# One layer of a gated token mixer and a grouped mixture of experts: the order of work from the last attention heads to the output product is changed

### Which function is being tuned?

```python
def hybrid_mixer(x, ...):                      # x: 256 tokens x 1024
    proj = x @ w_in                            # split into the inputs of three branches
    ...
    y_a = gated_rms_norm(o_a, dn_z, dn_norm_w) # branch 0: gated delta rule, 4 heads
    y_b = stick_breaking_attention(sb_q, sb_k, sb_v)   # branch 1: 8 heads of 64
    xc = causal_depthwise_conv(lru_x, lru_conv_w) + lru_conv_b
    y_c = jax.nn.gelu(lru_y) * rg_lru(xc, ...) # branch 2: a = exp(log_a), b = sqrt(1 - a*a) * (i * x),
                                               #           h_t = a_t h_(t-1) + b_t
    gates = jax.nn.sigmoid(x @ w_merge + b_merge).reshape(B, T, 3, D)
    merged = (gates[:, :, 0] * (y_a @ w_up_dn) + gates[:, :, 1] * (y_b @ w_up_sb)
              + gates[:, :, 2] * (y_c @ w_up_lru))
    return merged @ w_out

def reference(x, ...):
    mix = hybrid_mixer(x, ...)
    x = layer_norm(DEEPNORM_ALPHA * x + mix, ln1_g, ln1_b)
    ffn = grouped_moe(x, w_router, b_router, moe_w1, moe_w3, moe_w2)   # 16 experts, 2 a token
    return layer_norm(DEEPNORM_ALPHA * x + ffn, ln2_g, ln2_b)
```

### What was edited?

- The first upward product stands inside the heads' loop, ahead of the last two heads' value products. The upward products use three pairs of PSUM banks (0-1, 2-3, 4-5), not two, and the output product uses banks 6, 7, 0, 1. Product `i` waits for merge `i - 3`, not `i - 2`.
- ScalarE makes the two exponentials of the third branch at the end of the loop's last turn with a head. Its Tanh, the high part of unit UP0+2 and Sqrt come ahead of the copy of the second branch's result; the first gate's sigmoid comes behind it.
- ScalarE copies the high part of the third branch's result and of both halves of `merged` (VectorE did). The copies of `merged` stand behind the high parts of all four output units. The fourth unit's high part has memory of its own.
- VectorE makes the low part of output unit OUT0+1 (GpSimd did). Its merges stand at other places.
- The places of the experts' halves are in another order, and some are loaded at other points.

```diff
-        out_hi = [... (qk_at, tmp_at, y_at, dn_at)]
+        out_hi = [... (qk_at, tmp_at, y_at, dn_at + 6 * 4096)]
...
+        def up_banks(i):
+            return 2 * (i % 3), 2 * (i % 3) + 1
+        MIX = (6, 7, 0, 1)
+        X1T = (4, 5, 6, 7)
...
 # loads (SyncE)
                 if n == OUT0:
                     sp.wait_ge(S["yc_ready"], 1)
                     load_half(2)
-                    load_half(3)
                 if n == OUT0 + 2:
                     sp.wait_ge(S["merged_ready"], 4)
-                    load_half(4)
+                    load_half(3)
             sp.wait_ge(S["up_psum"], N_UPS)
-            for k in (5, 6, 7):
+            for k in (4, 5, 6):
                 load_half(k)
             sp.wait_ge(S["merged_ready"], N_UPS)
+            load_half(7)
             load_half(8)
+            sp.wait_ge(S["merged_split"], 2)
             load_half(9)
...
 # GpSimd
             for n in range(UP0 + 2, N_DENSE):
-                split_lo(n)
+                if n != OUT0 + 1:
+                    split_lo(n)
...
 # ScalarE
+                if k == SB_H - 1:
+                    act.wait_ge(S["lru_log_a"], 1)
+                    step(nc.scalar.activation(far, lrf, ACT.Exp, scale=2.0))
+                    step(nc.scalar.activation(flat(la), lrf, ACT.Exp))
...
+            step(nc.scalar.activation(lq, lrf, ACT.Tanh), "lru_a")
+            split_hi(UP0 + 2)
+            act.wait_ge(S["lru_var"], 1)
+            step(nc.scalar.activation(far, far, ACT.Sqrt, scale=-1.0), "lru_b")
             for b in range(2):
                 act.wait_ge(S["yb_psum"], 1)
                 step(nc.scalar.activation(flat(y_hi[1][...]), bank(6 + b), ACT.Copy), "yb_ready")
-            act.wait_ge(S["lru_log_a"], 1)
-            step(nc.scalar.activation(far, lrf, ACT.Exp, scale=2.0))
-            step(nc.scalar.activation(flat(la), lrf, ACT.Exp))
-            step(nc.scalar.activation(lq, lrf, ACT.Tanh), "lru_a")
             gate_sigmoid(0)
-            split_hi(UP0 + 2)
-            act.wait_ge(S["lru_var"], 1)
-            step(nc.scalar.activation(far, far, ACT.Sqrt, scale=-1.0), "lru_b")
             split_hi(UP0 + 3)
             gate_sigmoid(1)
             split_hi(UP0 + 4)
+            act.wait_ge(S["yc_ready"], 1)
+            step(nc.scalar.activation(flat(y_hi[2]), flat(yT[:, 2]), ACT.Copy), "yc_hi")
             gate_sigmoid(2)
             split_hi(UP0 + 5)
-            act.wait_ge(S["y_split"], 3)
-            split_hi(OUT0)
-            split_hi(OUT0 + 1)
-            act.wait_ge(S["up_psum"], N_UPS)
-            split_hi(OUT0 + 2)
-            act.wait_ge(S["merged_split"], 2)
-            split_hi(OUT0 + 3)
+            for n in range(OUT0, N_DENSE):
+                split_hi(n)
+            for half in range(2):
+                act.wait_ge(S["merged_ready"], N_UPS - 1 + half)
+                part = slice(half * 1024, (half + 1) * 1024)
+                step(nc.scalar.activation(flat(xh[:])[:, part], flat(merged)[:, part], ACT.Copy),
+                     "merged_hi")
...
 # TensorE
+            def up_product_dense(i):
+                n = i // 2
+                pe.wait_ge(S["y_split"], n + 1)
+                if i == 0:
+                    pe.wait_ge(S["unit_read"], N_ALL - CONV_UNITS)
+                elif i >= 3:
+                    pe.wait_ge(S["merged_ready"], i - 2)
+                ub = [bank(up_banks(i)[j // 2])[:, (j % 2) * T:(j % 2 + 1) * T] for j in range(4)]
+                up_cols = [P * j for j in range(4)]
+                hi_products(UP0 + i, ub, up_cols, 4, y_hi[n], y_lo[:, n], range(4))
+                lo_products(UP0 + i, ub, up_cols, 4, y_hi[n], range(4)).then_inc(S["up_psum"], 1)
...                                                    # in the heads' loop
+                if k == SB_H:
+                    up_product_dense(0)
                 if k >= 2:
                     h = k - 2
...
-            for i in range(N_UPS):
-                ...
-                if i >= 2:
-                    pe.wait_ge(S["merged_ready"], i - 1)
+            for i in range(1, N_UPS):
+                up_product_dense(i)
...
 # VectorE
+            dve.wait_ge(S["lru_a"], 1)
+            step(stt(far, far, 1.0, lq, ALU.add, ALU.mult), "lru_var")
...
+            dve.wait_ge(S["lru_b"], 1)
+            step(tt(flat(li), flat(li), far, ALU.mult))
+            for b in range(2):                         # as before, now here
+                dve.wait_ge(S["yb_ready"], b + 1)
+                ...
             for c in range(LRU_CH):
                 last = nc.vector.tensor_tensor_scan(lr[:, c, :], la[:, c, :], li[:, c, :], 0.0, ...)
+                if c == 1:
+                    merge(0)
             ...
             step(tt(flat(yT[:, 2]), flat(lr), flat(raw["ly"]), ALU.mult), "yc_ready")
-            split_y(2)
-            for i in range(2, N_UPS):
-                merge(i)
-                if i >= N_UPS - 2:
-                    half = slice((i % 2) * 1024, (i % 2 + 1) * 1024)
-                    step(copy(flat(xh[:])[:, half], flat(merged)[:, half]))
-                    step(tt(flat(xl[:])[:, half], ...), "merged_split")
+            merge(1)
+            dve.wait_ge(S["yc_hi"], 1)
+            step(tt(flat(y_lo[:, 2]), flat(yT[:, 2]), flat(y_hi[2]).bitcast(F32), ALU.subtract), "y_split")
+            merge(2)
+            merge(3)
+            dve.wait_ge(S["hi_ready"], OUT0 + 2)
+            tt(w_lo[:, (OUT0 + 1) % RAW_SLOTS, :], raw_unit(OUT0 + 1), hi_place(OUT0 + 1).bitcast(F32),
+               ALU.subtract).then_inc(S["lo_out1"], 1)
+            for half in range(2):
+                merge(N_UPS - 2 + half)
+                part = slice(half * 1024, (half + 1) * 1024)
+                dve.wait_ge(S["merged_hi"], half + 1)
+                step(tt(flat(xl[:])[:, part], flat(merged)[:, part], flat(xh[:])[:, part].bitcast(F32),
+                        ALU.subtract), "merged_split")
```

More of the change, by code:

```diff
@@ L152, in hybrid_layer @@
         w_bd = tmp4[:, 3, :].rearrange("p (n c o) -> p n c o", n=2, c=LRU_CH)
-        out_hi = [again(f"out_hi_{n}", [P, UNIT], at)[:] for n, at in enumerate((qk_at, tmp_at, y_at, dn_at))]
+        out_hi = [again(f"out_hi_{n}", [P, UNIT], at)[:] for n, at in enumerate((qk_at, tmp_at, y_at, dn_at + 6 * 4096))]
         small = sb("small", [P, 512])
@@ L258, in hybrid_layer @@
         S = {n: sem(n) for n in """x_in_0 x_in_1 rows_in small_in bd_in bd_zeroed ln_in ln2_in out_stored consts
-            xT_psum rows_psum ident_ready xh_ready xl_ready hi_ready lo_first lo_ready ba_hi_ready ba_split
+            xT_psum rows_psum ident_ready xh_ready xl_ready hi_ready lo_first lo_ready lo_out1 ba_hi_ready ba_split
             cols_ready ba_psum ba_copied ba_tok
@@ L266, in hybrid_layer @@
             z_psum z_log z_sp z_masked r_psum r_min att_ready yb_psum yb_ready
-            xc_ready lru_gate lru_log_a lru_a lru_var lru_b gelu_ready yc_ready gates_ready
-            up_psum merged_ready merged_split mix_psum ln_var ln_rstd x1_ready x1T_psum x1T_ready x1T_last rt_psum sm_in sm_exp mask_ready pos_psum rounds_ready
+            xc_ready lru_gate lru_log_a lru_a lru_var lru_b gelu_ready yc_ready yc_hi gates_ready
+            up_psum merged_ready merged_hi merged_split mix_psum ln_var ln_rstd x1_ready x1T_psum x1T_ready x1T_last rt_psum sm_in sm_exp mask_ready pos_psum rounds_ready
             pick_ready pick_gate_ready gathered xgT_act xgT_dve used y0_psum pickT_psum pickT_ready
@@ L322, in ring_half @@
             return ring[:, slot, half * UNIT:(half + 1) * UNIT]
[L325 to L328, removed]
+        places = [ring_half(3, 0), ring_half(4, 1), ring_half(3, 1), ring_half(5, 0), ring_half(4, 0),
+                  ring_half(2, 0), ring_half(2, 1), ring_half(5, 1), flat(tmp4[:, 2:4, :]),
+                  flat(dn[:, 0:2, :]), ring_half(0, 0), ring_half(0, 1), ring_half(1, 0), ring_half(1, 1),
+                  flat(dn[:, 6:8, :]), flat(tmp4[:, 0:2, :]), flat(xin[:]), flat(dn[:, 4:6, :]),
+                  flat(dn[:, 2:4, :])]
         LN2_PLACE = HALVES % PLACES
@@ L754, in _ @@
                 nc.scalar.activation(x1T[:, n % 2 * 4:n % 2 * 4 + 4, n // 2 * P:(n // 2 + 1) * P],
-                                     heads(4 + n), ACT.Copy).then_inc(S["x1T_ready"], 1)
+                                     heads(X1T[n]), ACT.Copy).then_inc(S["x1T_ready"], 1)
             for c in range(TC):
@@ L824, in wait_lo @@
                     pe.wait_ge(S["lo_first"], n + 1)
+                elif n == OUT0 + 1:
+                    pe.wait_ge(S["lo_out1"], 1)
                 else:
-                    pe.wait_ge(S["lo_ready"], n - LO_FIRST + 1)
+                    pe.wait_ge(S["lo_ready"], n - LO_FIRST + 1 - (n > OUT0))
             def hi_products(n, dst, w_cols, ks, x_hi, x_lo, js):
@@ L1083, in _ @@
                             for part in (mh, ml):
-                                mm(bank(2 * c + n), part[:, k, :], wh[:, k, :],
```

(27 more changed lines are left out.)

### What does the profiler show before the change?

The page is one execution under the profiler, slowest core; times in us unless marked ns, Lnnn a source line. Parts: engine busy times, 40 slices in busy tenths (PEclk is TensorE's granted clock), DMA queues, the critical chain, the costliest instruction groups (busy, mean ns, idle before and its releaser), DMA issues.

```text
span 586.0 us, 8344 instructions
## 1 busy us (share of the span) xinstructions
PE 535.4 (91%) x3417; PEld 397.1 (68%) x3417; DVE 234.3 (40%) x351; ACT 213.2 (36%) x255; POOL 230.5 (39%) x199
## 2 busy tenths in 40 slices
PE   4999999999999999999877963999999999999981
PEld 3999979999998988888876863433543444344330
DVE  3499526522212992263879355120211112011106
ACT  3253793342455648679831151010101101010102
POOL 7377796745335866464999630000000000000000
PEclk9999999999999999999889965999999999999996
DMA  8755543442323542337659487499999999999981
GB/s 239 220 171 157 177 145 84 132 144 73 120 97 97 176 150 83 110 106 260 229 229 372 202 336 309 180 425 421 422 420 422 422 420 422 419 422 421 422 358 72
DMA packets 54365, 147.77 MB, mean 252 GB/s; under 512 B 4942, under 2 KB 35895, under 8 KB 42039
## 3 DMA queue, kind: packets, MB, share of 16 engines
q1 hardware_dynamic: 52950, 145.93, 65.8%
q0 software_dynamic: 288, 1.05, 0.6%
q10 hardware_dynamic: 1088, 0.26, 0.2%
HBM read 146.18 MB, written 1.05 MB: 251 GB/s over the span
## 4 chain that ended last, share of the span: by engine, by line
PE 62%; POOL 7%; DVE 6%; DMA 5%; ACT 4%; issue 2%; DVEq 0%; ACTq 0%; POOLq 0%
PE ps L1142 25%; PE ps L837 12%; POOL w_lo L523 7%; PE ps L848 6%; DMA ring<-in_moe_w_dram 5%; PE ps L1127 3%; PE ps L808 3%; PE ps L1165 2%; PE ps L964 2%; PE ps L957 2%; ACT w_hi L559 1%; PE ps L1084 1%; PE ps L1089 1%; DVE qk L1410 1%; PE ps L1034 1%
## 5 line engine op out<-in xcount | busy, mean ns | idle before, releaser
L523 POOL TENSOR_TENSOR w_lo<-ring,w_hi 128x512 fp32r<-128x512 f32 x136 | 183.4, 1380 | 104.6 <-ACT w_hi L559 104.2
L837 PE MATMUL ps<-xh,w_hi 128*128 128x256 f32 x480 | 122.2, 293 | 5.4 <-ACT w_hi L559 4.3
L837 PE MATMUL ps<-xl,w_hi 128*128 128x256 f32 x480 | 118.4, 285 | 0.0
L837 PEld LDWEIGHTS ps<-xh,w_hi 128*128 128x128 f32 x480 | 93.2, 194 | 7.6 <-issue 5.1
L837 PEld LDWEIGHTS ps<-xl,w_hi 128*128 128x128 f32 x480 | 93.4, 195 | 0.5 <-issue 0.5
L1142 PE MATMUL ps<-ring,qk 128*64 128x512 f32 x320 | 84.3, 593 | 0.2 <-DMA ring<-in_moe_w_dram 0.2
L559 ACT ACTIVATE w_hi<-ring 128x2048 fp32r<-128x2048 f32 x36 | 68.9, 1914 | 30.8 <-PE ps L848 18.6
L848 PE MATMUL ps<-xh,w_lo 128*128 128x256 f32 x480 | 64.6, 285 | 0.0
L848 PEld LDWEIGHTS ps<-xh,w_lo 128*128 128x128 f32 x480 | 60.1, 191 | 0.5 <-POOL w_lo L523 0.2
L1142 PEld LDWEIGHTS ps<-ring,qk 128*64 128x64 f32 x320 | 27.0, 137 | 44.7 <-issue 44.3
L1142 PE MATMUL ps<-ring,yT 128*64 128x512 f32 x168 | 49.8, 596 | 0.2 <-ACT yT L781 0.2
(11 more groups left out here) (311 smaller groups left out, 869.0 us busy)
## 6 DMA issues: line engine op xcount, KB each, us to landing
ring<-in_moe_w_dram SPq DMA_DIRECT2D x61, 1024.0 KB, 18.9
dn<-in_moe_w_dram SPq DMA_DIRECT2D x20, 1024.0 KB, 20.8
ring<-in_w_in_dram SPq DMA_DIRECT2D x18, 1024.0 KB, 5.8
ring<-in_w_merge_dram SPq DMA_DIRECT2D x12, 1024.0 KB, 5.3
tmp<-in_moe_w_dram SPq DMA_DIRECT2D x10, 1024.0 KB, 19.0
xin<-in_moe_w_dram SPq DMA_DIRECT2D x5, 1024.0 KB, 21.9
ring<-in_w_out_dram SPq DMA_DIRECT2D x4, 1024.0 KB, 5.5
ring<-in_w_up_dn_dram SPq DMA_DIRECT2D x2, 1024.0 KB, 5.1
```

What stands on the lines that cost most here:

```text
L523: last = nc.gpsimd.tensor_tensor(w_lo[:, n % RAW_SLOTS, part], raw_unit(n)[:, part], hi_place(n)[:, part].bitcast(F32), ALU.subtract)
L837: mm(dst[j], wh[:, k, o:o + P], rhs[:, k, :], start=(k == 0 and rhs is x_hi and j % 2 == 0), stop=False, skip_group_check=True)
```

### How fast was the old version?

| | |
|---|---|
| median of 3 executions | 586.72 us (586.49 to 587.89) |
| the profiled execution's own time | 587.73 us |
| its span in the profile | 586.0 us |
| mean granted TensorE clock | 0.963 of full |
| busy: TensorE (PE), VectorE (DVE) | 535.4 us, 234.3 us |
| busy: ScalarE (ACT), GpSimd (POOL) | 213.2 us, 230.5 us |
| moved from HBM | 146.18 MB |

### What was predicted before the run?

It took GpSimd's pace to bound the stretch from 279.5 us: 8 us gained, 9 lost, 1.5 to 2 of GpSimd waits gained, 2 of clock lost, about 0.9 us worse; 587.6 us, range 583.0 to 591.5.

### Faster or slower?

The kernel now needs 0.9% more time.

| | before | after |
|---|---|---|
| median of 4 executions each | 587.31 us (586.49 to 588.41) | 592.48 us (591.93 to 593.67) |
| ratio of the two, 95% interval | | 1.009 (1.0073 to 1.0107) |
| the profiled execution's own time | 587.73 us | 591.93 us |
| its span in the profile | 586.0 us | 590.2 us |
| sixth upward product ends | 312.53 us | 307.14 us |

A forecast was written before the change was run, and what follows sets the result against it.

The forecast's parts named there:

- The chain through the load: Between sixth upward product and output product: load 5.5 us, high part 1.9, copy about 1.1, subtraction 2.2; 10.7 us against 1.7.
- The fall of the clock: At the output product's start: after 11 us idle TensorE's clock is 0.50 for about 4 us, costing about 2 us.
- The sixth product's end: Sixth upward product, ahead of the output product: ends at about 304.5 us instead of 312.5, so 8 us gained.
- This way to a slower time: Ahead of the sixth product: GpSimd beside busier VectorE and the later second branch delay it 2 us more, giving 590 us.
- GpSimd no longer limits the output product: At the output product: GpSimd, with one unit less, no longer holds it; 1.5 to 2 us of waits gained.
- The shift passes to the end: From the output product's end on: experts wait for that end, so its shift carries over to the whole time.
- no clear difference: Whole kernel: about 0.9 us worse than before; chance 0.38 for a time within 0.3%.

### Why was the prediction wrong?

**The main cause.** The copy of the first half of `merged` to its high part had been moved to ScalarE, behind the high parts of the third and the fourth output unit, and the fifth merge on VectorE behind the low part of the second. The fourth unit can be loaded only when the sixth upward product has freed its slot. So load, high part, copy and subtraction ran one behind the other with TensorE idle for 11.9 us, where it had been idle for 1.7. With the copy ahead of the fourth unit and the low part of the second behind the first half of `merged`, and nothing else, the kernel took 585.01 us instead of 592.48, 0.35% less than the kernel before (interval 0.18 to 0.51%). The rest of the change is thus worth a small gain, and these two orders cost 7.5 us, against a measured loss of 5.2. The order on ScalarE was in the prediction; the one on VectorE was not. Either alone is hidden in part by the other: moving the copy alone brought 2.85 us, moving the low part alone 0.25.

**The chain through the load: right, a little short.** The prediction had the output product wait, behind the sixth upward product, for the fourth unit's load, its high part, the copy and the subtraction, and the forecast that this would eat the gain ahead of it held. Its size was 10.7 us and it came to 11.9. The load was taken at 5.5 us, the median of the kernel before, and took 7.3. It took 5.35 us in a kernel where it began 1.4 us later with the same loads ahead of it, and 5.0 where it began 3.7 us later and three loads of the experts were moved behind it; which of the two counts for how much stays open. The subtraction took 1.5 us, not 2.2, which gave a part back.

**The fall of the clock: right.** The prediction put 2 us on a half clock after the long idle. The granted clock stood at 0.50 to 0.56 in the output product's first 4 to 5 us, and the product took 24.2 us where 24 were forecast. At full clock each of its eight parts takes 2.72 us, 21.8 in all; so the fall cost about 2.4 us. Before, at full clock, the product had taken 24.0 us, with one wait for GpSimd of 1.5 us in it, so the two kernels differ by only 0.2 us here.

**The sixth product's end: this is the step that failed.** "I estimate the sixth upward product to end at about 304.5 us instead of 312.5", so 8 us gained; it ended at 307.14, and 5.4 were gained. Two thirds of the miss of 4 us at the output product's end is this term. The third upward product needs the second branch's low part, and VectorE makes that behind the product with Sqrt's result, in program order. The sum had no term for this. VectorE's product had taken 1.24 us before, and it took 4.38. So TensorE was idle for 3.6 us; at 1.24 us it would have been idle for about 0.5, an estimate from these two numbers. Its clock fell to 0.50, and the 32 products of the next unit took 5.58 us instead of 3.84. With the second branch's copy and low part put ahead of Sqrt the sixth product ended at 305.0 us, 0.5 from the forecast, and the kernel took 589.23 us, 3.25 less. This way to a slower time was in the prediction as its strongest, with 2 us and 590 us, but as an exception and not in the sum.

**"GpSimd no longer limits the output product": right, for a reason that hid its size.** It waited for none of GpSimd's pieces, because it started late. With the copy ahead of the third and the fourth unit's high part, and the second unit's low part behind the first half of `merged`, it started at 308.3 us and waited 3.5 us for GpSimd, and the time stayed at 584.99 us.

**The shift passes to the end: right but for 0.9 us.** The output product ended 5.05 us later and the first product on expert weights came 4.17 us later; from there both kernels took 216.6 us. The difference is the gathering of tokens, from the chains of the kernel before and the kernel after:

```profile
362.88 6.56 PE ps L1127 x32
```

```profile
367.97 5.66 PE ps L1144 x32
```

So 587.6 us was forecast within 583.0 to 591.5, and 592.48 came, just above the range. The forecast called for no clear difference: it set a gain of 8 us that was too large by 2.6 against a gap that was too small by 1.2, and these two misses have the same sign.

### What carries over to other kernels?

When work moves to another engine, look at what now stands ahead of it in that engine's program order, and follow each of those instructions back to the buffer that it waits for: a copy of 1 us behind a weight split inherits the load and the slot of that split. A reordering has to be judged with all such delays together, since taking away one (2.85 us) or the other (0.25 us) says little of both (7.5 us). And a duration from the old trace holds for the old neighbours: a transfer's with the queue that it had, an engine's with the engine that ran beside it.

### What did the runs show of the hardware?

VectorE and GpSimd slow each other here, and which of the two pays differs. The product of two SBUF operands of 128 x 1024 f32 took 4.38 us in the kernel after, from 276.22 to 280.6 us. GpSimd's four pieces beside it ran on with no gap, from 274.48 to 279.51 us, at 1.3 us each, two of them begun behind VectorE's product, at 276.99 and 278.24 us; VectorE's product ended 1.1 us behind the last of them, close to the 1.24 us that it took in the kernel before. In the kernel with the second branch's copy and low part ahead of Sqrt it took 3.30 us and again ended 1.1 us behind the last of four pieces of 1.3 us.
In the kernel before the same product took 1.24 us, from 281.86 to 283.10 us, and there GpSimd paid. Its piece that began at 281.98 us took 2.26 us, where the piece ahead of it took 1.29:

```profile
281.98 2.26 POOL L523 TENSOR_TENSOR w_lo<-ring,w_hi 128x512 fp32r<-128x512 f32 x1
```

In the kernel with the copy ahead of the third unit a subtraction of 128 x 2048 took VectorE 3.27 us, and the piece of GpSimd that began beside it took 3.31 us, against 1.26 with VectorE idle. The Trainium skill, "SBUF — State Buffer", section "Who interferes with whom", says that a VectorE instruction with two SBUF inputs contends with a GpSimd instruction that reads SBUF, and that the order of issue decides who blocks. The contention shows in all of these cases, and the order agrees in the kernel before, where the product was the first to begin and the piece behind it took 2.26 us. In the kernel after, two pieces that began behind the product went ahead of it at 1.3 us each, so the order of issue does not tell who pays there, and the measurement stands; what decides between the two outcomes was not tried.

The fall of the clock behind the same idle is not certain. TensorE was idle for 3.6 us ahead of the third upward product in six of the kernels. In five of them the clock was at 0.50 to 0.52 for at least 2 us from 282 or 284 us on, and in the profiled execution with the copy ahead of the fourth unit alone it stayed at 1.00. There the 32 products took 4.09 us, not 5.58, and the sixth product ended at 306.3 us and not at 307.1. Part of the 2.85 us won there may be this:

```profile
284.00:286.00 2.00, 2.00 (x19) 2.00 (x18) 1.97 (x2) 0.96 (x1) 2.00 (x2) 1.00 1.02 391
```

The fourth unit's load of 1 MB took from 5.0 us, in the kernel where no expert's load stood ahead of it, to 7.3 us in the changed kernel, whose DMA engines were at 0.9 to 1.06 of their time in every 2 us from 302 to 318 us. In the kernel before they had been at 0.00 to 0.08 from 302 to 308 us.
